# Final norm of a hybrid decoder step: output turned to tokens block by block inside the down product

### Which function is being tuned?

```python
def rms_norm(x, w=None):
    x32 = x.astype(jnp.float32)
    y = x32 * lax.rsqrt(jnp.mean(x32 * x32, axis=-1, keepdims=True) + EPS)
    if w is not None:
        y = y * w.astype(jnp.float32)
    return y.astype(x.dtype)
...
        ff, s_cv = conv_ffn(h, st_conv[l], conv_w[l], conv_b[l], w_up[l], w_down[l])   # ends in y @ w_down
        x = x + g2 * ff
...
    y = rms_norm(x, final_norm_w)
```

### What was edited?

The turn to tokens moves into the down product, block by block. A block is written to `x1b` (two buffers, each read back from HBM for its block) instead of into `x1f`; VectorE multiplies it with the norm's weight into `yw`; two chunks into the next block TensorE transposes its six pieces (two feature tiles by three groups of tokens) and sums its squares over the features with one-column products, which leave the sums with tokens on the partitions; ScalarE evicts it unscaled into `ytm`, and VectorE adds the sums to `meansq`. At the end the eighth block goes the same way, ScalarE takes three roots of one column, VectorE the reciprocal, and VectorE, ScalarE and GpSimd multiply `ytm` with it in place, the first 128 prompt tokens, the second 128 and the 32 sample tokens respectively; the prompt is stored in eight DMAs of 256 KB, and the sample in one. The addition of squares on GpSimd and the final product with ones over 288 columns are gone. A table of ScalarE's square root is loaded ahead of the last block.

```diff
...
@@ -188,11 +189,14 @@
         xh = sb("xh", [P, KT, T], F32R, stack=split)
         xl = sb("xl", [P, KT, T], F32R, stack=split)
         split.close()
-        dno = sb("dno", [P, 4, T])
+        dno = sb("dno", [P, 2, TS])
         sqd = sb("sqd", [P, 2, T])
-        sqf = sb("sqf", [P, 2, T])
-        sb("spare", [P, 8, T])
-        x1f = sb("x1f", [P, KT, T])
+        yw = sb("yw", [P, 2, T])
+        x1b = sb("x1b", [P, 2, 2, T])
+        ytm = sb("ytm", [P, 3, D])
+        rsy = sb("rsy", [P, 3])
+        meansq = sb("meansq", [P, 3])
+        sb("spare", [P, 192 + 4 * T - 2 * TS - 16 - 2 * T])
         cs = sb("cs", [P, KT, 32])
         arows0 = sb("arows0", [P, CN])
         sel = sb("sel", [P, NB])
...
@@ -316,10 +321,6 @@
         up.close()
         cts = sb("cts", [2 + NS * 2, 2, 512], stack=ffn)
         ffn.close()
-        last = ExitStack()
-        yT = sb("yT", [P, KT, T], stack=last)
-        ytm = sb("ytm", [P, 3, D], stack=last)
-        last.close()
         ps = ctx.enter_context(nc.psum_tensor("ps", [P, 2, 2, 512], F32))
         R = ctx.enter_context(nc.psum_tensor("R", [P, 3, 512], F32))
...
@@ -503,13 +505,15 @@
             with sp.Fori(0, 2) as i:
                 down_stage(i)
-            for tt in range(3):
-                sp.wait_ge(y_c, 4 * (tt + 1))
-                if tt < 2:
-                    sp.dma_start(y_prompt[0, P * tt:P * (tt + 1), :], ytm[:, tt, :]).then_inc(st_y, 16)
-                else:
-                    sp.dma_start(y_sample.rearrange("b t d -> (b t) d"), ytm[0:TS, 2, :]).then_inc(st_y, 16)
-            sp.wait_ge(st_y, 48)
+            for g in range(4):
+                for tt, done in ((0, y_w), (1, y_c)):
+                    sp.wait_ge(done, (KT // 2 if tt == 0 else 14) + g + 1)
+                    sp.dma_start(y_prompt[0, P * tt:P * (tt + 1), 512 * g:512 * g + 512], ytm[:, tt, 512 * g:512 * g + 512]).then_inc(st_y, 16)
+            sp.wait_ge(y_w, KT // 2 + 5)
+            sp.wait_ge(zab, ZAB_Y)
+            sp.dma_start(y_sample.rearrange("b t d -> (b t) d"), ytm[0:TS, 2, :]).then_inc(st_y, 16)
+            sp.wait_ge(st_y, 16 * 9)
             sp.wait_ge(st_n, 32)
             sp.wait_ge(st_cv[0], 32 * 6)
             sp.wait_ge(st_cv[1], 32 * 5)
@@ -877,7 +881,28 @@
             with pe.Fori(0, 6) as i:
                 stream(up1_base(i), "s" * 8)
-            def down(i, g0=None):
+            def tokens(b):
+                if b == 0:
+                    pe.wait_ge(rs_done, 4)
+                    pe.wait_ge(ada_free, UNITS + 32 + FREE)
+                pe.wait_ge(y_w, b + 1)
+                pe.wait_ge(y_c, 2 * b)
+                pe.wait_ge(y_s, b)
+                for m in range(2):
+                    for t in range(2):
+                        o = R[:, t, P * m:P * (m + 1)] if b == 7 else R[:, 0, 2 * P * t + P * m:2 * P * t + P * (m + 1)]
+                        tr(o, yw[:, m, P * t:P * (t + 1)])
+                    tr(ab[0:TS, 16 + P * m:16 + P * (m + 1)], yw[:, m, TP:T])
+                pe.wait_ge(x2_sq, b + 1)
+                for t in range(3):
+                    w = P if t < 2 else TS
+                    for m in range(2):
+                        x = mm(ab[0:w, t:t + 1], sqd[:, m, P * t:P * t + w], ones[:, 0:1], start=m == 0, stop=m == 1)
+                x.then_inc(y_t, 1)
+            def down(i):
                 for u in range(4):
                     pe.wait_ge(bank_free[u % 2], down_base(i)[1] + u // 2 + FREE)
                     for s in range(11):
@@ -885,6 +910,8 @@
                         if isinstance(i, int) and u == 0:
                             pe.wait_ge(ff_lo, 2 * (s + 1) + FREE)
                         chunk(down_base(i)[0] + k + 1, k, s == 0, s == 10, u % 2, ffh, ffl, KC * s, nothing())
+                        if s == 1 and 4 * i + u:
+                            tokens(4 * i + u - 1)
                         if i == 0 and k % 2 == 0 and k < 22:
                             g = k // 2
                             pe.wait_ge(ab_tail, 44 + FREE)
@@ -896,24 +923,7 @@
             down(0)
             down(1)
-            pe.wait_ge(x2_acc, 8)
-            for t in range(2):
-                x = mm(R[:, 0, 0:T], ones[:, :], sqf[:, t, :], start=t == 0, stop=t == 1)
-            x.then_inc(ms_done, 1)
-
-            for tt in range(3):
-                w = P if tt < 2 else TS
-                for g in range(4):
-                    e = 4 * tt + g
-                    pe.wait_ge(y_w, 4 * (g + 1))
-                    if e < 3:
-                        pe.wait_ge(tl_c, 11)
-                        pe.wait_ge(rs_done, 6)
-                    if e >= 3:
-                        pe.wait_ge(y_c, e - 2)
-                    for t in range(4):
-                        x = tr(R[0:w, e % 3, P * t:P * (t + 1)], yT[:, 4 * g + t, P * tt:P * tt + w])
-                    x.then_inc(y_t, 1)
+            tokens(7)
         @block.scalar
@@ -1263,21 +1273,38 @@
                         if g >= 2:
                             act.wait_ge(st_cv[g % 2], 32 * (g // 2))
                         A(cts[:, g % 2, :], R[0:2 + NS * 2, 1 + g % 2, :], ACT.Copy).then_inc(tl_c, 1)
+                    b = 4 * i + k // 11
+                    if k % 11 == 3 and b:
+                        evict(b - 1)
                     if k % 11 == 10:
-                        b = 4 * i + k // 11
+                        if b == 7:
+                            A(warm[:, :], epsc[:, :], ACT.Sqrt)
                         act.wait_ge(x2_a, b + 1)
-                        if b >= 1:
-                            act.wait_ge(x2_acc, b)
-                        A(sqd[:, :, :], x1f[:, 2 * b:2 * b + 2, :], ACT.Square).then_inc(x2_sq, 1)
+                        act.wait_ge(y_t, b)
+                        A(sqd[:, :, :], x1b[:, b % 2], ACT.Square).then_inc(x2_sq, 1)
+            def evict(b):
+                act.wait_ge(y_t, b + 1)
+                A(ytm[:, 0:2, 2 * P * b:2 * P * (b + 1)], R[:, 0, :].rearrange("p (t c) -> p t c", t=2), ACT.Copy).then_inc(y_c, 1)
+                A(ytm[0:TS, 2, 2 * P * b:2 * P * (b + 1)], ab[0:TS, 16:16 + 2 * P], ACT.Copy).then_inc(y_c, 1)
             down(0)
             down(1)
-            root(3, R[:, 0, 0:T], 1.0 / D)
-            for e in range(0, 12, 2):
-                act.wait_ge(y_t, e + 1)
-                if e:
-                    act.wait_ge(y_c, e)
-                w = P if e < 8 else TS
-                A(ytm[0:w, e // 4, 512 * (e % 4):512 * (e % 4) + 512], R[0:w, e % 3, :], ACT.Copy).then_inc(y_c, 1)
+            act.wait_ge(y_t, 8)
+            act.wait_ge(zab, ZAB_Y - 1)
+            act.wait_ge(y_s, 7)
+            for t in range(3):
+                w = P if t < 2 else TS
+                x = A(rsy[0:w, t:t + 1], ab[0:w, t:t + 1], ACT.Sqrt, bias=meansq[0:w, t:t + 1], scale=1.0 / D)
+            x.then_inc(rs_done, 1)
+            act.wait_ge(rs_done, 6)
+            for g in range(4):
+                a, b = 512 * g, min(512 * g + 512, 14 * P)
+                x = A(ytm[:, 1, a:b], ytm[:, 1, a:b], ACT.Copy, scale=rsy[:, 1:2])
+                if g == 3:
+                    act.wait_ge(y_t, 8)
+                    x = A(ytm[:, 1, b:], R[:, 1, 0:2 * P], ACT.Copy, scale=rsy[:, 1:2])
+                x.then_inc(y_c, 1)
         @block.vector
@@ -1650,36 +1677,56 @@
             with dve.Fori(0, 6) as i:
                 up_stream(up1_base(i), "s" * 8, None, 16 + i)
+            def mean(b):
+                dve.wait_ge(y_c, 2 * b + 2)
+                if b == 0:
+                    dve.wait_ge(zab, ZAB_Y - 1)
+                else:
+                    dve.wait_ge(y_s, b)
+                STT(meansq[:, 0:2], ab[:, 0:2], 1.0 / D, meansq[:, 0:2], ALU.mult, ALU.add)
+                STT(meansq[0:TS, 2:3], ab[0:TS, 2:3], 1.0 / D, meansq[0:TS, 2:3], ALU.mult, ALU.add).then_inc(y_s, 1)
             def down(i):
                 for k in range(44):
                     if i == 0 or k + LEAD < 44:
                         lo(down_base(i), k + LEAD)
                     if k % 11 == 10:
                         b = 4 * i + k // 11
-                        kt = slice(2 * b, 2 * b + 2)
+                        if b:
+                            mean(b - 1)
                         g2 = mod[:, 5 * KT + 2 * b:5 * KT + 2 * b + 2, :]
+                        x2 = x1b[:, b % 2]
                         if b == 0:
-                            dve.wait_ge(back_1, 16)
                             dve.wait_ge(ada_free, UNITS + 32 + FREE)
+                        dve.wait_ge(back_1[b % 2], 16 * (b // 2 + 1))
                         dve.wait_ge(used, down_base(i)[0] + k + 1 + FREE)
-                        do = dno[:, 2 * (b % 2):2 * (b % 2) + 2, :]
-                        if b >= 2:
-                            dve.wait_ge(x2_a, b - 1)
-                        TT(do[:, :, 0:TP], ps[:, b % 2, :, 0:TP], g2[:, :, 0:1].to_broadcast([P, 2, TP]), ALU.mult).then_inc(x2_m, 1)
```

(59 more changed lines are left out.)

### What does the profiler show before the change?

How to read it: one execution, slowest core, us unless ns; L and a number is a source line. 1 busy time by engine, 2 the same in 40 slices (tenths; PEclk the granted TensorE clock), 3 DMA queues, 4 the chain that set the end, 5 groups by cost and what they waited for, 6 DMA issues and landing times.

```text
span 2367.2 us, 42486 instructions
## 1 busy us (share of the span) xinstructions
PE 2282.5 (96%) x17440; PEld 2092.9 (88%) x17440; DVE 1095.1 (46%) x1433; ACT 1007.0 (43%) x1367; POOL 327.1 (14%) x452
## 2 busy tenths in 40 slices
PE   5899999999999999999999996999999999999997
PEld 2289998999998899889888886999999999999996
DVE  0245446455464444344444546554554555544443
ACT  2346454453454335343433435444444434433332
POOL 2000121212221212111211223000000000010000
PEclk8699999999999999999999997999999999999998
DMA  9967666666656576576565563666565555655552
GB/s 320 365 200 196 190 203 189 181 214 189 203 183 181 180 226 205 189 235 206 184 220 189 164 211 128 207 188 202 186 194 187 188 167 161 207 159 168 162 169 76
DMA packets 406624, 460.01 MB, mean 194 GB/s; under 512 B 14699, under 2 KB 379811, under 8 KB 405265
## 3 DMA queue, kind: packets, MB, share of 16 engines
q1 hardware_dynamic: 394401, 409.54, 54.8%
q0 software_dynamic: 11744, 46.03, 5.9%
q10 hardware_dynamic: 336, 2.36, 0.3%
HBM read 431.48 MB, written 26.39 MB: 193 GB/s over the span
## 4 chain that ended last, share of the span: by engine, by line
PE 91%; DMA 3%; issue 3%; ACT 1%; DVE 1%; SPq 0%; POOL 0%; POOLq 0%; ACTq 0%; DVEq 0%
PE ps L547 27%; PE ps L548 25%; PE ps L549 25%; PE ab L558 3%; DMA uraw<-in_ada_w 3%; PE R L526 2%; PE R L720 1%; PE R L747 1%; PE ps L623 1%; PE R L701 0%; PE ab L565 0%; SPq L462 0%; PE R L732 0%; PE R L832 0%; PE R L825 0%
## 5 line engine op out<-in xcount | busy, mean ns | idle before, releaser
L547 PE MATMUL ps<-xh,whi 128*128 128x288 f32 x3968 | 1203.8, 303 | 21.8 <-issue 13.0
L1293 DVE TENSOR_TENSOR wlo<-raw,whi 128x1024 fp32r<-128x1024 f32 x584 | 736.8, 1264 | 1019.2 <-ACT whi L931 1018.0
L548 PE MATMUL ps<-xl,whi 128*128 128x288 f32 x3968 | 1175.4, 296 | 0.0
L549 PE MATMUL ps<-xh,wlo 128*128 128x288 f32 x3968 | 1175.3, 296 | 0.0
L931 ACT ACTIVATE whi<-raw 128x1024 fp32r<-128x1024 f32 x584 | 615.9, 1057 | 879.0 <-PE ps L549 791.5
L547 PEld LDWEIGHTS ps<-xh,whi 128*128 128x128 f32 x3968 | 750.3, 189 | 99.3 <-issue 88.0
L548 PEld LDWEIGHTS ps<-xl,whi 128*128 128x128 f32 x3968 | 750.5, 189 | 0.0
L549 PEld LDWEIGHTS ps<-xh,wlo 128*128 128x128 f32 x3968 | 749.9, 189 | 0.0
L547 PE MATMUL ps<-ffh,whi 128*128 128x288 f32 x704 | 209.5, 298 | 0.0
L549 PE MATMUL ps<-ffh,wlo 128*128 128x288 f32 x704 | 207.5, 295 | 0.0
L548 PE MATMUL ps<-ffl,whi 128*128 128x288 f32 x704 | 207.2, 294 | 0.0
(11 more groups left out here) (355 smaller groups left out, 1591.8 us busy)
## 6 DMA issues: line engine op xcount, KB each, us to landing
raw<-in_w_in SPq DMA_DIRECT2D x288, 512.0 KB, 4.9
raw<-in_w_up SPq DMA_DIRECT2D x176, 512.0 KB, 3.6
araw<-in_ada_w SPq DMA_DIRECT2D x96, 512.0 KB, 3.9
raw<-in_w_down SPq DMA_DIRECT2D x88, 512.0 KB, 3.5
uraw<-in_ada_w SPq DMA_DIRECT2D x64, 512.0 KB, 8.6
raw<-in_w_out SPq DMA_DIRECT2D x32, 512.0 KB, 3.5
araw_up<-in_ada_w SPq DMA_DIRECT2D x32, 512.0 KB, 4.4
S<-in_state_hgrn POOLq DMA_DIRECT2D x16, 512.0 KB, 5.0
```

What stands on the lines that cost most here:

```text
L547: mm(o, whi[:, s, kk, cols], hi[:, kt0 + kk, :], start=first and kk == 0, stop=False)
L548: mm(o, whi[:, s, kk, cols], lo[:, kt0 + kk, :], start=False, stop=False)
L549: x = mm(o, wlo[:, s, kk, cols], hi[:, kt0 + kk, :], start=False, stop=last and kk == KC - 1)
L1293: TT(wlo[:, s], raw[:, s], whi[:, s].bitcast(F32), ALU.subtract).then_inc(lo_done, 1)
```

### What were the times without the change?

| | |
|---|---|
| time, median of 3 runs (lowest to highest) | 2364.63 us (2359.71 to 2371.36) |
| the profiled execution, its own time and its span | 2369.21 us, 2367.2 us |
| PE, PEld busy, share of the span | 96%, 88% |
| DVE, ACT, POOL busy, share of the span | 46%, 43%, 14% |
| stretch 2080 to 2340 us, in the down product: busy PE, DVE, ACT, POOL | 260.00, 110.04, 89.39, 18.20 us of 260; granted clock 1.00, DMA share 0.48 |
| stretch 2340 to 2368 us: busy PE, DVE, ACT, POOL | 12.54, 12.57, 7.75, 1.39 us of 28; granted clock 0.67 |
| stores of the output: issue to landing | 1024 KB 3.9 us each (two), 256 KB 2.6 us |
| the stretch from 2340 us in the DMA view | 2.36 MB, peaks of 433 to 468 GB/s |

### What happened to the run time?

New time over old: 1.0027, so close to no change.

| | before | changed |
|---|---|---|
| median of 20 runs | 2366.95 us | 2373.49 us |
| ratio, 95% interval | | 1.0027 [1.0017, 1.0036] |
| profiled execution, own time and span | 2369.21, 2367.2 us | 2369.66, 2367.6 us |

The changed kernel is 0.27% slower, about 6.4 us. Two of the 20 runs before took 3008.78 and 7808.52 us, and without them their median is 2366.25 us. The two profiled spans differ by only 0.4 us, because single executions differ before the change acts: the down product begins at 2055.29 us in the one and at 2050.52 in the other, although the work up to there is the same. So I compare two stretches inside each trace: the down product, from the start of its first product to the start of its last, and the tail, from the end of its last product to the end of the span.

The account below looks back on a forecast made before the run. TensorE was taken to bound the down product and a plain chain the tail. 13 us added in the stream minus 11.5 saved behind it gave about +1.5 us: 2366 us, range 2356 to 2376, within 0.5% at chance 0.70.

Parts of the forecast that it names:

- 13 us more in the stream: Down product, seven turns: six transposes 0.7 us and twelve float32 instructions 1.1 to 1.3 us, 1.9 us a block.
- TensorE's work is paid in full, the other engines' is hidden: Down product: TensorE always busy, other engines and DMA queues half free, so only work added to TensorE costs time.
- The strongest way to the other side: Down product: TensorE waits 1.5 us or more at each of seven turns, about 2378 us; chance of over 0.5% slower 0.15.
- The saving in the tail: Behind the last product: the end comes about 15 us after it instead of 26.5, saving 11.5 us.
- Up to the inverse root: Tail: gate, residual and weight 2.4 us, six transposes and six one-column products 3, three roots and reciprocal 1.3.
- four multiplications of 512 columns 2.8: Tail, behind the reciprocal: scaling the output by four multiplications takes 2.8 us, with the stores overlapping.
- The stores: End of the tail: 2.36 MB at 400 GB/s need 6 us, from about 8 us after the last product.

Follow-up runs that it names:

- both edits: Changed kernel with squares of the first seven blocks back on GpSimd and sample rows multiplied on VectorE: median 2363.78 us, ratio 0.9993 against the kernel before.

### Why was the prediction right in its main step and off in one term?

**The main cause.** The change moves work onto the one engine that has no free time. In the down product TensorE is busy throughout, so each of the seven turns to tokens made the stream longer by 1.85 us: the down product took 299.14 us instead of 285.07. Leaving only TensorE's work at these turns out, so that most of the output is not computed, brought it back to 286.23 us and the kernel to 0.9969 of the time before. The tail behind the last product shrank only from 26.55 to 17.65 us, which does not pay for it: 14.1 - 8.9 = +5.2 us in the traces, and +6.4 us by the ratio of the runs, 1.0027 (medians 2366.95 and 2373.49).

**The forecast** was 2366 us with a range of 2356 to 2376, as 13 us more in the stream and 11.5 less behind it, and no change beyond 0.5%. The measured time lies in the range, 7.5 us above the forecast, and 0.27% above the kernel before; 2.3 us of the 7.5 come from the kernel before, which ran at 2366.95 us here and at 2364.63 when the forecast was made. The range was wide, 20 us for a change of 6.

**TensorE's work is paid in full, the other engines' is hidden.** Right. The prediction took 1.9 us a turn and 13 us for seven from small transposes and nine-column products seen elsewhere in the stream. Measured were 12.9 us by two removals: 8.3 us with the sums of squares of the seven blocks put back on GpSimd, which takes the one-column products out of the stream, and 4.6 us more with the transposes left out too. A further 1.2 us, a pitch of 0.1333 instead of 0.1328 us over all large products, was not foreseen and is not explained; ahead of the down product the pitch is the same before and after.

A one-column float32 product costs as much an instruction as a transpose of 128 columns, 0.11 us, and there are two instructions to a float32 product. Its price is not in its one column but in the block of squares that it needs as weights: with 128 columns of weights the instructions start 0.11 us apart, with 32 they start 0.03 us apart, one moving column in both. The Trainium skill, TensorE: Matmul & The Clock Gate, section LDWEIGHTS (loading the stationary operand), gives the load as the number of weight columns divided by 1.2 in ns, and by that the eight loads of 128 and four of 32 columns would take 0.96 us, an estimate. The trace has 1.10 us for the twelve, near it, at the full clock. At half the clock it disagrees: there the ones with 128 weight columns start 0.21 us apart, twice what the formula gives.

**The strongest way to the other side**, that TensorE would also wait at each turn because VectorE and ScalarE do their splits first, did not happen. In the changed kernel the first transpose of a turn starts 0.13 us behind the product ahead of it, the ordinary pitch, and in the kernel that keeps the waits and leaves TensorE's work at the turns out the products follow each other without a seam.

**The saving in the tail is the step that missed.** The prediction had 11.5 us, measured were 8.9. Up to the inverse root it was too careful: 6.7 us counted, 4.66 measured. Of these 2.0 us, 1.1 lie in the eighth block's transposes and products (1.9 us instead of 3), over which the clock stayed full in that trace; the rest lies in the gate and the weight (2.0 instead of 2.4) and in the roots and the reciprocal (0.75 instead of 1.3). Behind the root the prediction left 8.3 us to the end, and 13.0 were measured. It said "four multiplications of 512 columns 2.8" us, with the stores overlapped. They took VectorE 6.09 us, because one of them lasted 5.04 us instead of 0.48 while GpSimd multiplied the 32 sample rows. It treated three engines multiplying at once as free of each other, and this is the term that failed. With GpSimd's multiplication moved to the end of VectorE's, the four took 1.54 us, the sample rows 1.13 (5.09 on GpSimd), and the tail 14.28 us. The tail would then have been 12.3 us shorter than before, and the sum +1.8 us, next to the forecast +1.5. That closeness is partly luck: the stream was 1.1 us longer than forecast and the tail without the stall 0.8 us shorter, and in the changed kernel the caution of 2.0 us ahead of the root hid part of the 4.7 us missed behind it. The median moved the same way, from a ratio of 1.0027 to 0.9999 [0.9986, 1.0012].

The Trainium skill, SBUF — State Buffer, section Who interferes with whom, says that a VectorE instruction of the multiply-by-scalar kind in its two-port mode and a GpSimd instruction share one pair of ports, and that the second to start blocks until the first has finished. The trace agrees: VectorE's piece that started behind GpSimd's multiplication was not slowed but held, until 0.3 us past its end at 2359.80 us. That it ran in the two-port mode cannot be seen in the trace. ScalarE's multiplications beside it kept 0.49 to 0.72 us each.

**The stores.** The prediction's 6 us for 2.36 MB, "from about 8 us on", makes 14 us, and it wrote about 15. It was right as a floor: without the stall most of the bytes took 6.3 us at 341 GB/s, less than the 400 GB/s counted, and the span ended 1.4 us later, at 14.28. In the changed kernel they were further held by their order, as all are issued on one queue and the third waited for VectorE's blocked piece, with the transfers nearly idle (23 GB/s) for 3.4 us. What another order alone would give was not tried.

### What carries over to other kernels?

Before moving work from the end of a kernel into a stream, ask which engine it lands on: on a full engine every instruction is paid, so seven small turns of 1.85 us outweigh a tail shortened by 8.9. Work of one column is not cheap on TensorE if its big operand is the one that is loaded as weights. At the end of a kernel, give no large multiplication to GpSimd beside VectorE's, even if it looks free. Stores on one queue wait for the slowest piece ahead of them; ordering them by what is ready first is a thing to try, and was not tried here.

### What did the runs show of the hardware?

A multiplication of 32x1792 float32 values with a scalar for each row took 5.09 us on GpSimd (some 0.4 of it possibly held behind VectorE's first piece) and 1.13 us on VectorE.

With one moving column, float32 products started 0.11 us apart with 128 weight columns and 0.03 us apart with 32 at full clock, and 0.21 and 0.05 us apart at half.

The granted clock fell from full (2.4 GHz) to half (1.2 GHz) behind the last large product in every trace, but not at the same distance: after 2.1 us in the kernel before, 5.1 us in the changed kernel, 4.4 us with the sample rows on VectorE, 4.3 us without TensorE's work at the turns, 2.5 us with the squares back on GpSimd and 3.1 us with both edits. In the last two TensorE was at work when it fell: it had been idle for 2 us and had then issued transposes, with both edits one-column products too. In the changed kernel the twelve instructions of the squares were through by then. Of the twenty-four in the two variants all ran after the fall in the one and most in the other, and the tail was 3.0 and 2.5 us longer, against the 1.1 us that twelve more were expected to cost, as they do at full clock. As there is one trace a kernel, it is not shown that the edits moved the fall.

The start of a kernel can hide a change of this size in a single trace: the same work ahead of the down product ended at 2048.29 to 2055.29 us in the six profiled executions.
